# The value stage of a product-key expert layer with its two matmul operands exchanged

### Which function is being tuned?

```python
def one(xb):
    q = (xb @ wq).reshape(PEER_BLOCK, PEER_HEADS, 2, PEER_DK)
    s = jnp.einsum("nhpk,pek->nhpe", q, subkeys)
    ...                                   # two top-k rounds give idx and g
    act = jax.nn.gelu(jnp.einsum("nhed,nd->nhe", U[idx], xb), approximate=False)
    return jnp.einsum("nhe,nhed->nd", g * act, V[idx])
...
xs = xs + ms[5] * peer(hs, peer_wq[l], peer_subkeys[l], peer_u[l], peer_v[l])
```

### What was edited?

V becomes the stationary operand, in eight chunks of the model dimension (128 experts x 128), and the weights of all 384 tokens move. A tile has 24 products of 384 columns where it had 18 of 512. The sum stands in PSUM by chunks, one bank each, with the model dimension on the partitions, and is added to xT from there. ACT and DVE write the parts of V in chunk order, so they read the raw rows with a stride of 8 elements. Raw rows of V and its two parts get four homes each, two of them in the tiles that U uses in the score stage; loops run by four tiles.

```diff
+        VRAW = [RAW[:, 0, :], RAW[:, 1, :]] + [URAW[:, k, :, :].rearrange("p a b -> p (a b)") for k in range(2)]
+        VHI, VLO = [*WHI, *UHI], [*WLO, *ULO]
+        def by_chunk(w):
+            return w[:, :].rearrange("p (c m) -> p c m", c=KC)
+        def bank_of(c):
+            return (c + 2) % KC
...
@@ TensorE
-                    for tile in range(TT):
-                        tok = slice(tile * P, tile * P + P)
-                        for q, (e, w) in enumerate(((EHI, WHI), (EHI, WLO), (ELO, WHI))):
-                            for half in range(2):
-                                ins = nc.tensor.matmul(PS[:, 2 + 2 * tile + half, :], e[k][:, tok],
-                                                       w[k][:, 512 * half:512 * half + 512],
-                                                       start=first and q == 0, stop=last and q == 2)
-                        if last and tile + 1 < TT:
-                            ins.then_inc(s_vtile, 1)
+                    for c_ in range(KC):
+                        if first and bank_of(c_) < 2:
+                            pe.wait_ge(s_gel, P * (l + 1) + 1 + bank_of(c_))
+                        cols = slice(c_ * P, c_ * P + P)
+                        out = PS[:, bank_of(c_), 0:T]
+                        nc.tensor.matmul(out, VHI[j][:, cols], EHI[j % 2][:, :], start=first, stop=False)
+                        nc.tensor.matmul(out, VHI[j][:, cols], ELO[j % 2][:, :], start=False, stop=False)
+                        ins = nc.tensor.matmul(out, VLO[j][:, cols], EHI[j % 2][:, :], start=False, stop=last)
+                        if last and c_ < KC - 1:
+                            ins.then_inc(s_chunk, 1)
                     ins.then_inc(s_unit, 1)
...
-                pe.wait_ge(s_acc, TT * (l + 1))
-                for k in range(KC + 2):
-                    if k < KC:
...
-                        for tile in range(TT):
-                            ins = nc.tensor.transpose(PS[:, k % 2, tile * P:tile * P + P], chunk_view(XS[:, tile, :])[:, k, :], IDENT[:, :])
-                        ins.then_inc(s_at, 1)
-                    if k >= 2:
-                        mean_square(2 * l + 2, k - 2)
+                for k in range(KC):
+                    mean_square(2 * l + 2, k)
@@ ScalarE
+            def v_hi(l, i, j):
+                t = 4 * i + j
+                act.wait_ge(v_in[j], 16 * (P // 4 * l + i + 1))
+                if isinstance(i, int) and t < 2:
+                    act.wait_ge(s_unit, UNIT0[f"v{l}"] + t + 1)
+                elif isinstance(i, int) and t < 4:
+                    act.wait_ge(s_S, P * (l + 1) - 1 + t)
+                else:
+                    act.wait_ge(s_unit, UNIT0[f"v{l}"] + t - 1)
+                nc.scalar.activation(by_chunk(VHI[j]), chunk_view(VRAW[j]), ACT.Copy).then_inc(s_hi, 1)
...
+                v_hi(l, 0, 1)
                 s_tiles(act, at, S_REST - 2, s_step)
...
+                def v_step(i, j):
+                    w_hi(i, j)
+                    v_hi(l, i + (j + 2) // 4, (j + 2) % 4)
...
-                for tile in range(TT):
...
-                    nc.scalar.activation(XS[:, tile, :].rearrange("p (a b) -> p a b", a=2),
-                                         PS[:, 2 + 2 * tile:4 + 2 * tile, :], ACT.Copy).then_inc(s_acc, 1)
@@ VectorE
+            def v_lo(l, i, j):
+                dve.wait_ge(s_hi, UNIT0[f"v{l}"] + 4 * i + j + 1)
+                V.tensor_tensor(by_chunk(VLO[j]), chunk_view(VRAW[j]), by_chunk(VHI[j]).bitcast(F32), ALU.subtract).then_inc(s_lo, 1)
...
+                v_lo(l, 0, 1)
                 s_tiles(dve, at, S_REST - 2, s_step)
...
+                def v_step(i, j):
+                    w_lo(i, j)
+                    weigh(i + (j + 1) // 4, (j + 1) % 4)
+                    v_lo(l, i + (j + 2) // 4, (j + 2) % 4)
...
                 if l == 0:
                     lo("c_in", 0, 0)
                 for k in range(KC):
-                    dve.wait_ge(s_at, KC * l + k + 1)
-                    add_gated(k, k % 2, l, 40, s_res)
+                    if k < KC - 1:
+                        dve.wait_ge(s_chunk, (KC - 1) * l + k + 1)
+                    else:
+                        dve.wait_ge(s_unit, UNIT0[f"v{l}"] + P + 2)
+                    add_gated(k, bank_of(k), l, 40, s_res)
@@ the DMA queue
-            def load_v(l, t, k):
-                unit_free(UNIT0[f"v{l}"] + t)
-                sp.dma_start(RAW[:, k, :], peer_v[l, bass.ds(t * P, P), :]).then_inc(raw_in[k], 16)
+            def load_v(l, i, j):
+                t = 4 * i + j
+                if isinstance(i, int) and t < 2:
+                    unit_free(UNIT0[f"v{l}"] + t)
+                elif isinstance(i, int) and t < 4:
+                    slot_free(s_tr, P * (l + 1) - 3 + t)
+                else:
+                    slot_free(s_lo, UNIT0[f"v{l}"] + t - 1)
+                sp.dma_start(VRAW[j], peer_v[l, bass.ds(t * P, P), :]).then_inc(v_in[j], 16)
```

More of the change, by code:

```diff
@@ L66 @@
     _u += _n
-    _f += 16 * _d * _n // 2
+    _f += 0 if _name in ("v0", "v1") else 16 * _d * _n // 2
     _p += 0 if _name in ("v0", "v1", "a_out", "c_out") else _n
@@ L303, in build_step @@
         raw_in = [sem(f"raw_in{i}") for i in range(2)]
+        v_in = [sem(f"v_in{i}") for i in range(4)]
         s_hi = sem("s_hi")
@@ L334, in build_step @@
         s_wlo = sem("s_wlo")
-        s_acc = sem("s_acc")
-        s_vtile, s_yd = sem("s_vtile"), sem("s_yd")
-        s_at = sem("s_at")
+        s_chunk, s_yd = sem("s_chunk"), sem("s_yd")
         s_cm = sem("s_cm")
@@ L378, in s_tiles, with s_quads @@
                 step(i, 1)
-        NORM_BANK = (2, 0, 2, 0, 2)
+        def s_quads(eng, first, count, step):
+            assert first % 4 == 0 and count % 4 == 0
+            with eng.Fori(first // 4, (first + count) // 4) as i:
+                for j in range(4):
+                    step(i, j)
+        NORM_BANK = (2, 0, 2, 0, 2)
+        VRAW = [RAW[:, 0, :], RAW[:, 1, :]] + [URAW[:, k, :, :].rearrange("p a b -> p (a b)") for k in range(2)]
[4 more added lines that the diff above has]
+            return (c + 2) % KC
         def filled(stage, pair):
@@ L544, in _ @@
                 for k in range(2):
-                    load_v(l, k, k)
+                    load_v(l, 0, k)
                 blocks = range(SEGB * BESIDE_FIRST[l], SEGB * BESIDE_FIRST[l + 1])
@@ L612, in _, with v_load @@
                         s_step(l, load=False)(i, k)
[L614 to L628, removed]
+                def v_load(i, j, ahead=True):
+                    slot_free(s_wlo, P * l + 4 * i + j - 1)
+                    load_gs(l, 2 * i + j // 2, j % 2, j // 2)
+                    if ahead:
+                        load_v(l, i + (j + 2) // 4, (j + 2) % 4)
+                for j in (2, 3):
+                    load_v(l, 0, j)
+                load_v(l, 1, 0)
+                load_v(l, 1, 1)
+                v_load(0, 2, ahead=False)
+                v_load(0, 3, ahead=False)
+                quarter = P // QUARTERS
+                s_quads(sp, 4, quarter - 4, v_load)
                 for q in range(1, QUARTERS):
@@ L633, in _ @@
                             sp.wait_ge(s_sst[k], 16 * (P // 2 * (l + 1) + 1))
-                    v_loads(q * quarter, (q + 1) * quarter)
+                    last = q == QUARTERS - 1
+                    s_quads(sp, q * quarter, quarter - 4 * last, v_load)
+                    if last:
+                        for j in range(4):
+                            v_load(P // 4 - 1, j, ahead=j < 2)
             for tile, (by_act, by_dve) in enumerate(((1, 2), (3, 1), (2, 3))):
@@ L757, in norm @@
                         late_mod(LATE00 + BESIDE.index(k), 5)
+            def v_hi(l, i, j):
[8 more added lines that the diff above has]
+                nc.scalar.activation(by_chunk(VHI[j]), chunk_view(VRAW[j]), ACT.Copy).then_inc(s_hi, 1)
             def hi(stage, pair, k):
+                if stage in ("v0", "v1"):
+                    assert (pair, k) == (0, 0)
+                    return v_hi(int(stage[1]), 0, 0)
                 act.wait_ge(raw_in[k], filled(stage, pair))
@@ L763, in hi @@
                 if stage in ("a_out", "c_out"):
-                    nc.scalar.activation(WHI[k][:, :].rearrange("p (c m) -> p c m", c=KC), chunk_view(RAW[:, k, :]), ACT.Copy)\
-                        .then_inc(s_hi, 1)
+                    nc.scalar.activation(by_chunk(WHI[k]), chunk_view(RAW[:, k, :]), ACT.Copy).then_inc(s_hi, 1)
                 else:
@@ L953, in _, with w_hi @@
                     at += 2 * TURNS
+                v_hi(l, 0, 1)
                 s_tiles(act, at, S_REST - 2, s_step)
-                def w_hi(i, k):
-                    t = 2 * i + k
+                def w_hi(i, j):
+                    t = 4 * i + j
                     act.wait_ge(s_w, P * l + t + 1)
                     act.wait_ge(s_unit, UNIT0[f"v{l}"] + t + 1)
-                    nc.scalar.activation(EHI[k][:, :], SIN_[:, k, :], ACT.Copy).then_inc(s_whi, 1)
```

(91 more changed lines are left out.)

### What does the profiler show before the change?

One profiled execution on the slowest core, in us unless ns is written; L12 is line 12 of the kernel. 1 busy time (PEld: TensorE's weight loads), 2 busy tenths in 40 slices (PEclk: granted clock), 3 DMA queues, 4 the chain that ended last, 5 costly groups with the idle time before them and its releaser, 6 DMA issues.

```text
span 3067.9 us, 51618 instructions
## 1 busy us (share of the span) xinstructions
PE 2911.2 (95%) x15772; PEld 2613.0 (85%) x15772; DVE 2027.8 (66%) x3636; ACT 1213.2 (40%) x1639; POOL 660.7 (22%) x293
## 2 busy tenths in 40 slices
PE   4878899999999999999998989999999999999998
PEld 2746899999999978888888889999899988888886
DVE  2333488888899655555556547999989855555555
ACT  2223333333555433333333343433455533333333
POOL 0210044544433400000000004555433430000000
PEclk8859999999999999999999999999999999999999
DMA  6523387775577867777763335555467777777674
GB/s 198 150 86 89 101 234 208 214 220 177 162 207 209 225 214 224 225 225 226 225 209 91 104 96 168 165 163 173 130 195 209 203 222 220 227 224 226 223 225 138
DMA packets 508675, 569.94 MB, mean 186 GB/s; under 512 B 46584, under 2 KB 456468, under 8 KB 508564
## 3 DMA queue, kind: packets, MB, share of 16 engines
q1 hardware_dynamic: 508276, 568.43, 61.5%
q10 hardware_dynamic: 288, 0.13, 0.0%
HBM read 466.05 MB, written 102.37 MB: 185 GB/s over the span
## 4 chain that ended last, share of the span: by engine, by line
issue 65%; PE 19%; POOL 12%; DMA 1%; SPq 1%; DVE 1%; POOLq 0%; ACT 0%; ACTq 0%; DVEq 0%
PE PS L1272 17%; POOL ULO L678 11%; DMA MODR<-in_mod_w_dram 1%; POOL AR L665 0%; PE PS L1067 0%; POOLq L675 0%; SPq L448 0%; DMA RAW<-in_a_out_w_dram 0%; PE PS L1022 0%; PE PS L1006 0%; PE PS L1097 0%; PE PS L1098 0%; PE PS L1099 0%; POOL AR L670 0%; DMA RAW<-in_peer_v_dram 0%
## 5 line engine op out<-in xcount | busy, mean ns | idle before, releaser
L678 POOL TENSOR_TENSOR ULO<-UT,UHI 128x1024 fp32r<-128x1024 f32 x256 | 630.8, 2465 | 1713.3 <-ACT UHI L874 1713.3
L1246 PE MATMUL PS<-HH,UHI 128*128 128x384 f32 x2048 | 700.6, 342 | 14.0 <-POOL ULO L678 14.0
L1248 PE MATMUL PS<-HH,ULO 128*128 128x384 f32 x2048 | 686.4, 335 | 0.0
L1247 PE MATMUL PS<-HL,UHI 128*128 128x384 f32 x2048 | 686.1, 335 | 0.0
L1589 DVE STREAM_TRANSPOSE UT<-URAW 128x1024 f32<-128x1024 f32 x256 | 567.8, 2219 | 171.3 <-ACT UHI L874 62.4
L1424 DVE TENSOR_TENSOR WLO<-RAW,WHI 128x1024 fp32r<-128x1024 f32 x322 | 397.7, 1235 | 241.2 <-ACT WHI L767 240.2
L874 ACT ACTIVATE UHI<-UT 128x1024 fp32r<-128x1024 f32 x256 | 271.3, 1060 | 722.5 <-PE PS L1248 681.6
L1272 PE MATMUL PS<-WHI,EHI 128*128 128x512 f32 x1536 | 474.0, 390 | 3.5 <-DVE WLO L1424 3.5
L1272 PE MATMUL PS<-WHI,ELO 128*128 128x512 f32 x1536 | 473.7, 390 | 0.0
L1272 PE MATMUL PS<-WLO,EHI 128*128 128x512 f32 x1536 | 473.6, 390 | 0.0
L1246 PEld LDWEIGHTS PS<-HH,UHI 128*128 128x128 f32 x2048 | 386.0, 188 | 28.9 <-issue 20.9
(11 more groups left out here) (185 smaller groups left out, 2846.1 us busy)
## 6 DMA issues: line engine op xcount, KB each, us to landing
URAW<-in_peer_u_dram SPq DMA_DIRECT2D x1024, 128.0 KB, 3.0
RAW<-in_peer_v_dram SPq DMA_DIRECT2D x256, 512.0 KB, 4.2
gelu_dram<-GEL SPq DMA_DIRECT2D x256, 192.0 KB, 2.0
AR<-gates_dram SPq DMA_DIRECT2D x128, 384.0 KB, 3.6
SIN_<-gelu_dram SPq DMA_DIRECT2D x256, 192.0 KB, 3.1
gates_dram<-AR SPq DMA_DIRECT2D x80, 512.0 KB, 3.5
MODR<-in_mod_w_dram SPq DMA_DIRECT2D x24, 1024.0 KB, 5.5
MODR<-in_mod_w_dram SPq DMA_DIRECT2D x96, 256.0 KB, 3.3
```

The source lines that it names most:

```text
L678: pool.tensor_tensor(ULO[k][:, :], UT[:, k, :], UHI[k][:, :].bitcast(F32), ALU.subtract).then_inc(s_ulo, 1)
L1246: nc.tensor.matmul(PS[:, k, 0:T], UHI[k][:, cols], HH[:, c_, :], start=c_ == 0, stop=False)
L1247: nc.tensor.matmul(PS[:, k, 0:T], UHI[k][:, cols], HL[:, c_, :], start=False, stop=False)
L1248: ins = nc.tensor.matmul(PS[:, k, 0:T], ULO[k][:, cols], HH[:, c_, :], start=False, stop=c_ == KC - 1)
```

### How fast was the old version?

| what | value |
|---|---|
| median of 3 runs | 3066.65 us (3066.38 to 3069.89) |
| the profiled execution's own time | 3069.69 us |
| its span in the profile | 3067.9 us |
| PE busy | 2911.2 us (95%) |
| PEld (weight load) busy | 2613.0 us (85%) |
| DVE busy | 2027.8 us (66%) |
| ACT busy | 1213.2 us (40%) |
| POOL busy | 660.7 us (22%) |
| mean granted TensorE clock | 0.973 |
| value stage, first products to last, layers 0 and 1 | 1085 to 1609 us, about 2516 to 3041 us |

### Faster or slower?

New time over old: 1.0096, so slower.

The changed kernel takes 3097.06 us, median of four runs (3092.14 to 3100.53), against 3066.52 us of the kernel before (3066.23 to 3069.89) on the same chip: a ratio of 1.0096, 95% interval 1.0078 to 1.0113, 30 us slower. The prediction said 3073 us, range 3062 to 3083.

A forecast was written before the change was run, and what follows sets the result against it. The prediction took TensorE as the bound in both value stages. It summed 3066.65 + 20.5 (products) - 11.5 (ends) - 3.5 (wait for WLO) = 3072, plus 1 us for hand-overs at the entry: 3073 us, range 3062 to 3083.

The forecast's parts named there:

- The price of six more products a tile: Value stages: each product costs 13.3 ns beside its columns, so a tile takes 4.16 us and 256 tiles cost +20.5 us.
- strongest rival: Value stages: 13.3 ns belongs to alternating banks and weights, no 20.5 us, about 3052 us; faster by over 0.2%: 0.16.
- The entry: Value-stage entries: splitting the second V tile earlier should remove the 3.5 us that PE waits for WLO.
- The earlier split of V tile 1: Second V tile, split earlier: should remove PE's 3.5 us wait for WLO; no cost was counted.
- The stride: Operations on V in ACT and DVE: they have room for strided reads, so nothing was counted.
- the four homes: Buffers for V in the value stages: they relieve no wait in the steady stretch.
- The tail: Ends of both value stages: copies and transposes go, adds start 3.6 us early; -6.5 us second layer, about -5 first.

### Why the kernel became slower, and where the prediction failed

The change made the kernel 30 us slower (3066.5 to 3097.1 us). In the profiled executions 28.8 us came on top, and four terms make them up. The products of the value stages cost 20.5 us: a tile is now 24 products of 384 columns instead of 18 of 512, and each product carries a fixed price beside its columns. The entries of the value stages cost 10.9 us: V tiles 2 and 3 (counted from 0) are loaded late and split, with a stride, ahead of tile 1's weights, so PE waits and its clock falls. The score stages cost 4.9 us: the split of V tile 1, put ahead of their last tiles, makes PE wait there as well. The tails give 8.0 us back. With the exchange of the operands alone, without a stride, with two homes and with the result left permuted, the kernel took 3081.6 us, half of the loss.

**The price of six more products a tile (predicted +20.5 us): right.** The prediction took 13.3 ns beside 0.417 ns a column from two stages of the kernel before. A tile went from 4.08 to 4.16 us. The price goes with the product and not with the orientation or the banks: the old orientation cut to 384 columns has a step of 173 ns, and an order in which every product changes bank and weights leaves it at 579 products in 100 us. The prediction named as its strongest rival that the price belongs to the order of banks and weights; the 173.3 ns of the changed kernel, three products in a row on one bank, rule that out. The Trainium skill, "TensorE: Matmul & The Clock Gate", section "Wait — 56ns, not 53.3ns?", gives about 2.5 ns beside the columns for a product at full clock; the 13.3 ns measured here on fp32r products with a weight load each differ, and the measurement decides.

**The entry (predicted -3.5 us, and nothing for the stride and the homes): wrong, and the main error.** The prediction read that PE waits 3.5 us for the low part of V, took it for the second tile's, and counted it as removed because that tile is split earlier. In the kernel before those waits (1.6 and 1.8 us) stand ahead of the third tile, 36 products in, and come from its load. Timeline of before, layer 0:

```profile
1087.38 0.37 SPq L503 DMA_DIRECT2D RAW<-in_peer_v_dram  x1
...
1092.83 1.06 ACT L767 ACTIVATE WHI<-RAW 128x1024 fp32r<-128x1024 f32 x1 [1.44 <-DMA RAW<-in_peer_v_dram]
1093.92 1.23 DVE L1424 TENSOR_TENSOR WLO<-RAW,WHI 128x1024 fp32r<-128x1024 f32 x1 [1.95 <-ACT WHI L767]
...
1095.20 0.74 PE L1272 MATMUL PS<-WHI,EHI 128*128 128x512 f32 x2 [1.64 <-DVE WLO L1424]
```

The load is issued at 1087.38, behind the last stores of scores. With it issued ahead of three of those stores the waits fell to 0.2 and 0.4 us. Moving the second tile's split forward, which the change also does, does nothing for them: done in the kernel before, beside that earlier load, it gave 3063.7 us against 3061.3 with the load alone. The changed kernel kept the late loads and put the split of V tile 2 ahead of tile 1's weights, so the same late load now stops PE a tile earlier: 5.35 and 5.54 us, where before it was 1.6 and 1.8, and some 2.6 and 2.1 us behind them at 1.2 instead of 2.4 GHz. Over both value stages the entries cost 10.9 us more: the stages grew by 31.4 us, 20.5 of them for the products. With those two loads issued earlier the kernel took 3086.8 us and the clock stayed up at the entries. The predicted term was -3.5 us; it came out at +10.9.

**The earlier split of V tile 1 (predicted: only its gain).** The prediction gave it no price, and it has one. It stands ahead of the last tiles of the score stage on ACT and DVE, and VectorE's transposes of U and with them PE's products come late: PE waits 3.2 us in each layer, and the score stages are 3.1 and 1.8 us longer. The wait is 3.2 us in all six kernels that have this split there with the stride, 1.2 us in all five that have it there without the stride, and the three that leave the split where it was have none. The length of a whole score stage differs between kernels with the same code for it by up to some 3 us, so the wait is shown more surely than the 4.9 us.

**The stride (predicted: nothing).** In the steady stretch that is right, as long as V is split two tiles ahead: without the stride PE goes no faster there. But the strided split takes ACT 2.20 us instead of 1.05 and DVE 2.17 instead of 1.23, and it stands ahead of tile 1's weights at the entry; without it that wait was 3.6 us in layer 0 instead of 5.35. The profile of the kernel before has this price already: ACT's split for the output projections reads with the same stride, 16 times, 2172 ns each, and the prediction did not use it. Nor are the four homes idle in the changed kernel: with the stride and two homes a tile took 5.34 us, set by ACT and DVE in turn, and the kernel 3391.8 us. The Trainium skill, "SBUF — State Buffer", section "Door 1: The DMA port swizzle", says that accesses that cross to a new 16-byte line pay a penalty; a stride of 8 fp32 crosses at each element, and the doubled ACT time agrees.

**The tail (predicted -11.5 us): right in kind, measured -8.0.** From the last product to the norm's first operation layer 1 went from 11.1 to 6.2 us and layer 0 from 11.2 to 8.1. The prediction let the adds of VectorE set the tail and took 3.6 us of them as hidden; its terms, 5.8 - 3.6 + 1.65, make 3.9 us and not the 4.2 that it states. What fills the tail is TensorE's own 16 mean-square products, 6.0 us, which can't start before the last product of the value stage. With all adds held back until that product, layer 1's tail grew by 1.7 us and layer 0's by nothing, in one run.

**What stays open.** The four terms leave 0.5 of the 28.8 us, but the rest of the program is not equally long in both executions: it is 2.5 us shorter ahead of layer 0's score stage and 2.6 us longer between layer 0's tail and layer 1's score stage. The two cancel, and no run says where they come from.

### What carries over to other kernels?

Cost a stream of products by count and columns, from two widths in the same trace: with equal columns, fewer and wider products win, whichever operand stands still. Before a wait is credited to a change, find in the timeline which tile it stands ahead of and what its releaser was itself waiting for; an engine that works in order passes one late load on to everything queued behind it. Work that is moved forward delays what it is put ahead of, so look for the wait there too. Give a new access pattern the duration of a row that already has it, and ask who will own the tail once the present owner is out of it.

### What was not expected of the hardware?

- A weight load of 128x128 fp32r read with a stride of 8 elements lasts 0.34 us instead of 0.188 and is no longer hidden: products of 384 columns lie 0.242 us apart instead of 0.173, which took the kernel to 3504.8 us.
- The length of a wait alone does not say whether the clock falls. At the entries of the value stages it fell to its lower level after waits of PE of 5.4 and 5.5 us (changed kernel) and of 3.6 and 4.4 us (changed kernel without the stride), and stayed up after 1.2 us (early loads). Between them it went either way: in the kernel before it fell after a wait of 1.8 us ahead of V tile 2 in layer 1, and not after one of 1.6 us in layer 0 nor after one of 2.8 us ahead of layer 1's last score tile.
